# Adding the squares of channel chunks on VectorE ahead of the ones-matmuls of the RMS norms

**Profiler page.** One profiled execution on the slowest core, in us unless ns is written; L12 is line 12 of the kernel. 1 busy time (PEld: TensorE's weight loads), 2 busy tenths in 40 slices (PEclk: granted clock), 3 DMA queues, 4 the chain that ended last, 5 costly groups with the idle time before them and its releaser, 6 DMA issues.

```text
span 1439.6 us, 21537 instructions; the slowest of 8 cores (1433.5 to 1439.6 us)
## 1 busy us (share of the span) xinstructions
PE 1386.3 (96%) x7947; PEld 738.2 (51%) x7948; DVE 567.2 (39%) x1021; ACT 375.3 (26%) x719; POOL 43.1 (3%) x85
## 2 busy tenths in 40 slices
PE   4799999999999999999999979999999999999996
PEld 1355555555555555555555545555555555555553
DVE  2423522224222257877552236732442224322265
ACT  4513021110111234444334534331001110011132
POOL 0000000000000000000001111000000000000000
PEclk9899999999999999999999999999999999999998
DMA  9711171310712203003614796221131120311024
GB/s 246 146 23 34 26 147 30 58 31 1 147 30 38 51 17 59 17 1 63 115 30 87 134 170 111 36 39 30 30 59 30 30 39 21 59 30 31 0 101 148
DMA packets 25892, 89.75 MB, mean 62 GB/s; under 512 B 3776, under 2 KB 15168, under 8 KB 19776
## 3 DMA queue, kind: packets, MB, share of 16 engines
q0 software_dynamic: 11664, 66.20, 26.3%
q1 hardware_dynamic: 13552, 22.12, 4.7%
q10 hardware_dynamic: 576, 0.07, 0.0%
HBM read 142.97 MB, written 11.60 MB: 107 GB/s over the span
## 4 chain that ended last, share of the span: by engine, by line
PE 89%; DMA 4%; DVE 3%; ACT 2%; issue 2%; DVEq 0%; ACTq 0%; POOL 0%; SPq 0%; POOLq 0%
PE ps L421 83%; PE ps L410 2%; DMA Z<-cv 2%; DMA wsl<-wts 2%; DVE hT L793 1%; PE ps L515 1%; PE ps L526 1%; DVE xT L793 1%; DMA xT<-x 1%; PE ps L450 0%; PE ps L507 0%; PE ps L557 0%; PE ps L539 0%; DVE xT L814 0%; ACT rstd L621 0%
## 5 line engine op out<-in xcount | busy, mean ns | idle before, releaser
L421 PE MATMUL ps<-hT,wsl 128*128 128x440 bf16 (+1 forms) x4800 | 905.1, 350 | 18.6 <-DVE hT L793 10.2
L421 PEld LDWEIGHTS ps<-hT,wsl 128*128 128x128 bf16 x4800 | 469.5, 98 | 439.9 <-issue 36.5
L421 PE MATMUL ps<-U,wsl 128*128 128x440 bf16 (+1 forms) x2080 | 385.6, 347 | 0.0
L858 DVE TENSOR_TENSOR U<-ps,sg 128x440 bf16<-128x440 f32 (+1 forms) x220 | 133.9, 611 | 482.4 <-PE ps L421 479.5
L421 PEld LDWEIGHTS ps<-U,wsl 128*128 128x128 bf16 x2080 | 203.3, 98 | 179.0
L652 ACT ACTIVATE sg<-ps 128x440 f32<-128x440 f32 (+1 forms) x220 | 116.7, 533 | 600.7 <-PE ps L421 593.9
L814 DVE SCALAR_TENSOR_TENSOR xT<-ps,xT 128x440 f32<-128x440 f32 (+1 forms) x240 | 143.6, 609 | 137.1 <-PE ps L421 136.4
L793 DVE SCALAR_TENSOR_TENSOR hT<-xT,gains_sb,rstd 128x440 bf16<-128x440 f32 (+1 forms) x160 | 95.2, 665 | 86.9 <-ACT rstd L623 86.9
L606 ACT ACTIVATE sq<-xT 128x880 bf16<-128x880 f32 (+1 forms) x100 | 89.3, 923 | 102.2 <-DVE xT L814 56.5
L1042 POOL DMA_DIRECT2D wsl<-wts x48 | 25.5, 531 | 1116.6 <-PE ps L421 1051.0
L410 PE MATMUL ps<-sq,ones 128*128 128x440 bf16 (+2 forms) x208 | 45.3, 356 | 13.8 <-ACT sq L606 13.4
(11 more groups left out here) (62 smaller groups left out, 315.4 us busy)
## 6 DMA issues: line engine op xcount, KB each, us to landing
wsl<-wts POOLq DMA_DIRECT2D x44, 1024.0 KB, 8.9
Z<-ck POOLq DMA_DIRECT2D x16, 512.0 KB, 6.2
Z<-cv POOLq DMA_DIRECT2D x16, 512.0 KB, 8.6
xT<-x SPq DMA_DIRECT2D x16, 440.0 KB, 16.9
y<-xT SPq DMA_DIRECT2D x8, 880.0 KB, 4.0
wsl<-wts POOLq DMA_DIRECT2D x4, 768.0 KB, 7.3
xT<-x SPq DMA_DIRECT2D x4, 416.0 KB, 7.6
y<-xT SPq DMA_DIRECT2D x2, 832.0 KB, 3.9
```

Of the source, the lines that this page charges most:

```text
L421: ins = t.matmul(b[:, 0:n], lhsT=wsl[blk % 4][:, k * 512 + col:k * 512 + col + 128], rhs=rhs[:, k, C0[s]:C0[s] + n], start=(k == 0), stop= ...
L858: v.tensor_tensor(out=U[:, jl, c0:c0 + n], in0=bank(key)[:, 0:n], in1=sg[sgs.index.get(key, 0)][:, 0:n], op=ALU.mult).then_inc(*dve_out.ma ...
```

**Timings so far.**

- time, median of 3 runs: 1443.1 us (1442.52 to 1444.68)
- profiled execution: its time, its span: 1441.1 us, 1439.6 us (core 4, the slowest)
- spans of the 8 cores: 1433.5 to 1439.6 us, granted clock 0.988 to 0.993
- busy: TensorE matmul, VectorE, ScalarE: 1386.3 us (96%), 567.2 us (39%), 375.3 us (26%)
- chain that ended last: TensorE 89%, DMA 4%, VectorE 3%, ScalarE 2%

**Task.**

```python
def _rms(x, g):
    xf = x.astype(jnp.float32)
    y = xf * lax.rsqrt(jnp.mean(xf * xf, axis=-1, keepdims=True) + EPS)
    return (y * g.astype(jnp.float32)).astype(x.dtype)

def _swiglu_half(x, g, w_in, w_out):
    h = _rms(x, g)
    gate, up = jnp.split(h @ w_in, 2, axis=-1)
    return x + 0.5 * ((jax.nn.silu(gate) * up) @ w_out)

def _layer(x, ...):
    x = _swiglu_half(x, g_ffn1, w_ffn1_in, w_ffn1_out)      # norm f1
    z = _rms(x, g_mix) @ w_mix_in                           # norm mi
    ...                                                     # pool mixing, short convolution
    x = x + jnp.concatenate([p, cb * yc], axis=-1) @ w_mix_out
    x = _cross_attn(x, g_xq, w_xq, w_xo, mem_k, mem_v)      # norm xq
    x = _swiglu_half(x, g_ffn2, w_ffn2_in, w_ffn2_out)      # norm f2
    return x, ...                                           # then norm fin: y = _rms(x, g_final)
```

**Change tried.** For the norms mi, xq, f2 and fin, except the very last group of fin, VectorE folds the eight chunks of squares in place to two with three adds of two chunks each (chunks 2 and 3 onto 0 and 1, 6 and 7 onto 4 and 5, then 4 and 5 onto 0 and 1). TensorE then sums two chunks in place of eight. The norm f1, the memory's and the last group of fin keep eight matmuls. On VectorE the fold stands behind the second residual add of the next group (for a stage's last group, behind its squares). In the mixer's first step the norm of group 4 moves behind the unit `pa`, and the weight that places the samples' steps in attention counts a norm as 2 matmuls.

```diff
 def out_steps(name, nxt, order):
     for i, s in enumerate(order):
         for o in range(8):
             yield (name, s, o)
+            if o == 1 and i:
+                yield ("fold", nxt, order[i - 1])
             if o == 3 and i:
                 yield ("nrm", nxt, order[i - 1])
         yield ("sq", nxt, s)
+        if (nxt, s) == (nxt, order[-1]) and nxt != "fin":
+            yield ("fold", nxt, s)
...
             yield ("cc", s, i)
             yield ("ch", s, i)
+            yield ("pa", s, i)
             if (s, i) == (0, 0):
                 yield ("nrm", "mi", 4)
-            yield ("pa", s, i)
             yield ("cb", s, i)
...
-    cost = {"xq": 8, "xo": 8, "sc": 4, "av": 6, "nrm": 8, "sq": 0}
+    cost = {"xq": 8, "xo": 8, "sc": 4, "av": 6, "nrm": 2, "sq": 0, "fold": 0}
...
+        def folded_sum(key, n):
+            b = take(("nrm",) + key, act_ln)
+            pe.wait_ge(folded, key)
+            for k in range(2):
+                ins = t.matmul(b[:, 0:n], lhsT=ones1[:], rhs=sq[:, k, 0:n], start=(k == 0), stop=(k == 1))
+            ins.then_inc(*group.mark(("nrm",) + key))
+
+        def norm_sum(stage, s):
+            if stage == "f1" or (stage, s) == ("fin", ORDER_B[-1]):
+                ones_sum((stage, s), NS[s])
+            else:
+                folded_sum((stage, s), NS[s])
...
                 if step[0] == "nrm":
-                    ones_sum(step[1:], NS[step[2]])
+                    norm_sum(*step[1:])
...
+        def fold_squares(stage, s):
+            key = (stage, s)
+            n = NS[s]
+            for to, of, q in ((0, 2, 1), (4, 6, 3)):
+                dve.wait_ge(sq_made, key + (q,))
+                v.tensor_tensor(out=sq[:, to:to + 2, 0:n], in0=sq[:, to:to + 2, 0:n], in1=sq[:, of:of + 2, 0:n],
+                                op=ALU.add).then_inc(*dve_step.mark(("fold", stage, s, q)))
+            dve.wait_ge(dve_step, ("fold", stage, s, 3))
+            v.tensor_tensor(out=sq[:, 0:2, 0:n], in0=sq[:, 0:2, 0:n], in1=sq[:, 4:6, 0:n], op=ALU.add).then_inc(*folded.mark(key))
...
                 if step[0] == "nrm":
                     norm_apply(*step[1:])
+                elif step[0] == "fold":
+                    fold_squares(*step[1:])
```

More of the change, by code:

```diff
@@ L352, in build_program @@
     sq_made = Tally(sem("act_square_done"))
+    folded = Tally(sem("dve_squares_added"))
     act_ln = Tally(sem("act_ln_done"))
@@ L371, in build_program @@
     y_st = Tally(sem("dma_y_out"), 16)
-    tallies = [group, act_out, dve_out, sq_made, act_ln, rstd_made, h_made, act_copy, dve_step, mixed, const_made, kv_made,
+    tallies = [group, act_out, dve_out, sq_made, folded, act_ln, rstd_made, h_made, act_copy, dve_step, mixed, const_made, kv_made,
                init_in, poolw_in, mem_in, st_in, kv_st, st_st, y_st] + w_in + list(x_in.values()) + k_in + v_in
@@ L981, in mix @@
                     norm_apply(*step[1:])
+                elif kind == "fold":
+                    fold_squares(*step[1:])
                 elif kind == "scale":
```

**Outcome.** The kernel now needs 1.0% less time.

The time fell from 1443.8 to 1428.6 us (medians); the ratio is 0.9898 with a 95% interval of 0.9884 to 0.9911. Executions in which the cores of a die show a lower granted clock (one of the four after the change, with 0.82 to 0.83 and 1682 us) are left out of every time and ratio here. The profiled execution of the kernel after has a span of 1426.8 us on its slowest core, 1418.6 to 1426.8 us over the eight. Which core is slowest changes from execution to execution, since a core can reach the first of the folded sums 5 to 7 us later than its neighbours, before (505 to 510 us) and after (505 to 512 us) alike. What follows therefore compares distances on the same core between one norm's sum and the next.

What follows compares the result with a forecast made beforehand. The prediction took never-idle TensorE as the bound in the output stages: 1.12 us saved in each of 19 norms, 21 us in all, less 3 to 4, gives 1443.1 - 17.5 = 1425.5 us, range 1420 to 1436.

Steps and rivals of the forecast that it cites:

- The main cause: Output stages' norms: TensorE drops six of eight ones-matmuls in 19 norms, 1.12 us each, 21 us in all.
- the short one: Fold on VectorE: a bf16 add of 880 elements takes 0.61 us, as casts suggest, rather than 1.08 us at most.
- The loop: From ones-matmul to next ones-matmul: about 11.8 us with short folds, against TensorE's 12.3 us after, so folds stay hidden, barely.
- The step that was mis-sized: Deduction of 3 to 4 us from the full 21 us, for the mix stage's norm 4 and attention's waits for loads.
- one late norm in the mixer: Mix stage's norm 4: only three units of cover, squares end late, fold lengthens that wait; part of the 3 to 4 us.
- waits for loads: Attention waits for loads at times; part of the 3 to 4 us taken off, with no size of its own.
- The way to slower that the forecast named: VectorE stands at folds waiting for squares; long folds stretch the loop to 14.4 us, giving 1448 us; chance of slower 0.06.

**Why the prediction was right, and what it sized wrongly.**

The forecast was 1425.5 us, faster by 17.5; the kernel took 1428.6 us, faster by 15.

**The main cause.** TensorE runs 114 ones-matmuls fewer (six in each of 19 norms) in stages where it is the engine that is never idle: inside a stage the distance from one norm's sum to the next fell from 13.38 us, 72 matmuls at 0.186 us, to 12.26 us, 66 of them. The forecast worked out 1.12 us a norm and 21 us in all from eight matmuls in 1.49 us. With the adds kept and eight matmuls put back, the kernel took 1449.8 us, 21.1 us more than with two; between the first and the last of the sums it was 20.8 us, 1.09 a norm. This term was right.

**The size of the adds.** No row before the change had a bf16 add, and the forecast bounded it by 0.61 us (from casts) and 1.08 us (from float32 adds) and held the short one likelier. It measured 0.608 to 0.617 us. The Trainium skill's page "VectorE: DVE Perf Modes", in its section on the perf-mode tier table, gives tensor_tensor on bf16 in SBUF twice the float32 rate. These rows agree: 0.61 us against the 1.08 us that the float32 rows would make, and 0.5 ns for each further element against 1.07.

**The loop.** The forecast compared the loop of sum, reciprocal root, norm, residual adds, squares and fold with TensorE's own 12.3 us, said 11.8 us and called the fold hidden, barely. Measured, the loop takes 12.1 us. Its terms as the forecast named them add up to 11.6, and no row stood behind the last 0.2. The trace has 11.79 us from the sum's start to the fold's end, and 0.17 of it is time in which the squares are done but VectorE is still at a residual add, which had to wait for its output unit from TensorE and stands ahead of the fold. What the forecast left out is the 0.30 us from the fold's end to the next sum: 0.14 until TensorE starts and 0.16 that a stop of TensorE costs beside it. With two more adds in each fold the distance between sums rose from 12.26 to 12.95 us, and the kernel took 1440.5 us: two thirds of the gain were gone by the distances (9.9 of 15.0 us), nearly four fifths by the times (11.9 of 15.2), though VectorE was only 42% busy in the kernel that this was added to. The reasoning held, and the loop was sized 0.3 us too short.

**The step that was mis-sized** is the 3 to 4 us that the forecast took off the full 21 for one late norm in the mixer and for waits for loads; the runs show 6. Three things make it up.

First, the folds that are late. With the three adds left out the kernel took 1425.8 us, 2.8 us less; the distances show 2.7 us, at three places. The one in the mixer (the norm of the last token group, covered by three units of eight matmuls only) was forecast, though not as a wait that grows: the kernel before had none there. It costs 1.2 us, of which about 0.2 is a later wait of the pool mixing's matmuls for VectorE. The other two places were not forecast: the second of the mixer's norms, 0.6 us, and the second of the final ones, 0.9. In the norm ahead of each, ScalarE, which had not used Ln for a while, loads a table between the sum and the root:

```profile
512.08 0.52 PE L422 MATMUL ps<-sq,ones 128*128 128x416 bf16 x2
...
512.67 1.28 ACT L639 ACT_TABLE_LOAD   x1 [4.62 <-PE ps L422]
...
515.31 4.59 DVE L811 SCALAR_TENSOR_TENSOR hT<-xT,gains_sb,rstd 128x416 bf16<-128x416 f32 x8 [2.28 <-ACT rstd L641]
...
519.82 3.22 DVE L843 SCALAR_TENSOR_TENSOR xT<-ps,xT 128x440 f32<-128x440 f32 x6
...
524.20 0.62 DVE L825 TENSOR_TENSOR sq<-sq 128x880 bf16<-128x880 bf16 x1
...
524.96 0.53 PE L422 MATMUL ps<-sq,ones 128*128 128x440 bf16 x2 [0.47 <-DVE sq L825]
```

These timeline rows of the kernel after show that way once round the loop: the load of 1.28 us puts 3.23 us between sum and norm in place of 2.01. Two things make up for a part. This group has 416 tokens and not 440, so its norm takes 4.59 us in place of 4.79; and VectorE, being late, no longer waits for TensorE at the residual add ahead of the fold: the six adds take 3.22 us, where they take 3.46 in the other turns of the loop, which saves 0.23. So 12.09 us become 12.88 (12.09 + 1.22 - 0.20 - 0.23), which is the measured distance: TensorE needs 12.25 and loses 0.63 us, of which 0.47 shows as idle. In the final norms it is 3.29 us in place of 2.01 with no short group, 12.09 + 1.28 - 0.23 = 13.14, again the measured distance. In the stage whose first sum has no table load (attention's norms) the second norm gains its full 1.05 us. No run took the table load away; that it is the cause rests on these two sums and on the stage without it. The Trainium skill's page "ScalarE: Activation LUTs", section "What ACT_TABLE_LOAD costs", has 1.28 us for the load, as here, and 2.66 us with a drain added; the rows show only about 1.2 us more on this path.

Second, the weight by which the attention steps of the decoding samples are spread over the stage. The change lowered it from 8 to 2 for a norm, and the forecast gave that no price. Some steps moved by one unit and met two waits of TensorE on VectorE, 0.5 and 0.4 us, and longer waits for the samples' keys and values. With the weight alone put back, the distance from first to last sum was 1.8 us shorter, and one run took 1426.85 us. Of the 1.8 us, 0.8 is the same on all cores; 1.0 lies in the waits for loads, which differ between cores by more than that.

Third, the rest of what attention lost, about 1.4 us of 3.2, which the forecast named only as waits for loads. A wait of TensorE on ScalarE's copy at the first of the samples' steps is part of it: it takes 0.55 us and stayed with either weight. The remaining 0.85 us comes later, where the samples' loads are waited for. Those waits range from 6.3 to 9.2 us over the cores of one execution before the change, so it isn't known whether the 0.85 is a cost of the change at all.

The sum, in distances: 20.8 from matmuls, less 2.7 for late folds, 1.8 for the weight and 1.4 for the rest of attention, gives 14.9; they show 15.0, and the timed runs 15.2. The deduction of 3 to 4 us was not added up from rows; that 6 us still left the time within the stated range is due to the width of the range and not to a right reading. The way to slower that the forecast named, folds that stretch the loop, is real: at five adds a fold most of the gain is gone. What VectorE waits for ahead of the fold there is a unit of TensorE, though, and not the squares.

**What to carry to other kernels.**

Work that is taken off a saturated engine pays its full busy time, if the engine that takes it over closes its loop within the first engine's time; so add up the loop, from one result to the next of its kind, and do not judge by a busy share. Count in it the step that stands ahead of the new work on its engine: here the fold stands behind a residual add that waits for TensorE's own unit, which took 0.23 us and left 0.17 us of room. (No run had the fold one add earlier.) Look in that loop for steps that happen only the first time, such as a table load, since a loop that just fits has no room for them. Weights that place other work are part of a change: here moving that work cost up to 1.8 us, against 2.7 for the new work itself.

**What the runs showed of the hardware.**

Adds of 880 bf16 elements on VectorE that do not depend on each other overlap at their ends: each takes 0.61 us, but five in a row start 0.53 us apart, while the add that had to wait for the one before it started at 536.29 us, 0.11 us behind that one's end at 536.18. A count of adds times 0.61 us therefore overstates a run of independent adds and understates one of dependent ones.

A wait of TensorE costs 0.16 us more than the idle time that the profile shows for it: with idle times of 0.47, 0.71 and 0.81 us ahead of a sum, the distance to it grew by 0.63, 0.87 and 0.97 us against the kernel with the adds left out. In a row the matmuls of 440 columns start 0.186 us apart, though each is shown as 0.35 us long, which is the same 0.16 us.
